# Queries of a retrieval layer from whole float32 weight tiles, the first block of tokens first, and constant matmuls in the norms

## The edit

- The first two query tiles are no longer split: all eight are used whole as float32, and the turned norm is kept as float32 (`Y`) and not split.
- The norm of the last layer is made block by block; that of the first block starts after product 7 of 8 of the output projection, and VectorE's part of product 8 comes in between. Queries and scores of heads 0 to 3 for the first block come before all others (12 products of queries in place of 8, `PRODUCTS`).
- Slots of query tiles 0 to 3 come free after products 5 to 8, so tiles 4 to 7 are loaded then, and no longer after queries 1 to 4.
- The keys lie in another buffer, and the places for gathered rows are visited in another order (`PLACE_OF`).
- `stay_awake` puts 3 matmuls of constants before the turning of the norm in feed-forward layers 1 to 3, and 8 before that of the mixer.

```diff
@@ -219,7 +216,8 @@
                                       bank_full.at(FILLED2[x]), 1, slots=NS - 1))
             got["out"] = plan_out(A["w_out_2"][0], 0, NS - 1)
             wq = A["peer_wq_2"][0].rearrange("(k p) n -> p k n", p=128)
-            got["wq"] = [plan(wq[:, :, j * 256:(j + 1) * 256], (8, 256), query_done.at(j + 1), 1, split=j < WHOLE,
+
+            got["wq"] = [plan(wq[:, :, j * 256:(j + 1) * 256], (8, 256), query_done.at(j + 5), 1, split=False,
                               slots=NS - 1)
                          for j in range(8)]
             return got
...
@@ -446,12 +444,18 @@
                     last = e.transpose(PB[banks[kc]][:, b * 128:b * 128 + 128], src[:, b, kc * 128:(kc + 1) * 128], IDENT)
                 last.then_inc(*turned.up())
 
+        def stay_awake(e, bank, n):
+
+
+            for _ in range(n):
+                e.matmul(PB[bank][:, :], IDENT, CST[:, 0:512], start=True, stop=True)
+
...
@@ -544,6 +548,8 @@
         def ffn_tensor(e, i):
             base = 22 * i
             context = i == 3
+            if i:
+                stay_awake(e, 4, 3)
             turn_tensor(e, F_HN, TURN_FFN)
...
@@ -1027,34 +1033,32 @@
             return PB[(2, 3, 4, 7)[h % 4]][:, (h // 4) * 256:(h // 4) * 256 + 128 * (b + 1)]
 
         def project_out_tensor(e, tiles, x_before):
-            n = 0
-            for j in range(4):
+            for n in range(8):
+                j, b = n // 2, n % 2
                 w = tiles[j]
                 tile_ready(e, w)
-                if j == 0:
+                if n == 0:
                     for x in mm3_arriving(e, [(PB[b][:, 0:256], turned_halves(slice(b * 128, (b + 1) * 128)),
                                                weight_halves(w, slice(0, 256))) for b in range(2)]):
                         x.then_inc(*out_done.up())
-                    n += 2
+                if j == 0:
                     continue
-                for b in range(2):
-                    s = slice(b * 128, (b + 1) * 128)
-                    if n >= 4:
-                        e.wait_ge(x_done.sem, x_before + n - 3)
-                    mm3(e, PB[n % 4][:, 0:256], [(HTH[:, k, s], HTL[:, k, s]) for k in range(8)],
-                        [(w.h[:, k, :], w.l[:, k, :]) for k in range(8)]).then_inc(*out_done.up())
-                    n += 1
-
-        def project_out_vector(e, tiles, gate):
-            for j in range(4):
+                s = slice(b * 128, (b + 1) * 128)
+                if n >= 4:
+                    e.wait_ge(x_done.sem, x_before + n - 3)
+                mm3(e, PB[n % 4][:, 0:256], [(HTH[:, k, s], HTL[:, k, s]) for k in range(8)],
+                    [(w.h[:, k, :], w.l[:, k, :]) for k in range(8)]).then_inc(*out_done.up())
+
+        def project_out_vector(e, tiles, gate, products):
+            for n in products:
+                j, b = n // 2, n % 2
...
                 lows(e, tiles[j])
-                for b in range(2):
-                    bank = PB[(2 * j + b) % 4][:, 0:256]
-                    xv = X[:, b, j * 256:(j + 1) * 256]
-                    e.wait_ge(*out_done.next())
-                    e.tensor_tensor(bank, bank, gate[:, j * 256:(j + 1) * 256], ALU.mult).then_inc(*v_step.up())
-                    e.wait_ge(*v_step.last())
-                    e.tensor_tensor(xv, xv, bank, ALU.add).then_inc(*x_done.up())
+                bank = PB[n % 4][:, 0:256]
+                xv = X[:, b, j * 256:(j + 1) * 256]
+                e.wait_ge(*out_done.next())
+                e.tensor_tensor(bank, bank, gate[:, j * 256:(j + 1) * 256], ALU.mult).then_inc(*v_step.up())
+                e.wait_ge(*v_step.last())
+                e.tensor_tensor(xv, xv, bank, ALU.add).then_inc(*x_done.up())
 
         def project_out_scalar(e, tiles):
             for j in range(4):
...
@@ -1444,6 +1448,7 @@
         OUTS = ((0, 2), (1, 2), (0, 3), (1, 3))
 
         def mixer_tensor(e):
+            stay_awake(e, 5, 8)
             turn_tensor(e, M_HN, TURN_IN)
             tiles = iter(SECOND["in"])
...
@@ -2269,7 +2274,7 @@
             x.then_inc(*oo_done.up())
             mix_turn_vector(e, 1)
             e.wait_ge(*gated.next())
-            project_out_vector(e, SECOND["out"], G1)
+            project_out_vector(e, SECOND["out"], G1, range(7))
...
@@ -2308,7 +2313,7 @@
 
         H2 = [BANK_PAIRS[2 * b + 1][:, :] for b in range(2)]
         KEYT, SC = reg(16, 128), reg(8, 2, 2, 128)
-        KEYS = Region(BIG, reg.at, BIGN)(16, 128)
+        KEYS = Region(HIF, 4 * SLOT, 5 * SLOT)(16, 128)
 
         WK, CD, OH = reg(2, 256), reg(2, 16, 16), reg(4, 16, 16)
         IO16 = reg(16)
@@ -2317,9 +2322,16 @@
         BI, I1, I1F, ID = reg(2, 16), reg(2, 2, 16), reg(4, 16), reg(4, 16)
         IDX = reg(2, 128).bitcast(U32)
         GW, AV = reg(2, 8, 16), reg(2, 128)
-        KEY_BANKS = (4, 5, 6, 7)
-
-        HT_WHOLE = P_HN.rearrange("p b (k t) -> p k b t", t=128)
+        KEY_BANKS = (5, 3, 7, 2)
+
+        Y = HTF[:, 0:4096].rearrange("p (k t) -> p k t", k=8)[:, :, 256:512]
+
+        PRODUCTS = [(j, (b,)) for b in range(2) for j in range(4)] + [(j, (0, 1)) for j in range(4, 8)]
+        QUERIES = len(PRODUCTS)
+        QUERY_BANK = [3, 6] + [k % 2 for k in range(2, QUERIES)]
+        SCORED = {(j, b): k + 1 for k, (j, blocks) in enumerate(PRODUCTS) for b in blocks}
+
+        TURN_BLOCK = [(0, 1, 2, 4, 0, 1, 2, 4), (0, 1, 2, 0, 1, 2, 0, 1)]
...
@@ -2328,29 +2340,26 @@
         DIAG = HTF[:, 4096:4608].rearrange("p (a n) -> p a n", a=4)
 
 
-        PLACES = [(m[:, 4 * SLOT + k * 1024:4 * SLOT + (k + 1) * 1024], 0) for m in (RAW, HIF) for k in range(2)] + \
+        PLACES = [(m[:, 4 * SLOT + k * 1024:4 * SLOT + (k + 1) * 1024], free) for m, free in ((RAW, 0), (HIF, 3))
+                  for k in range(2)] + \
             [(reg(1024), 0) for k in range(2)]
 
-        for m, j_, free in [(HIF, 2, 1), (HIF, 3, 1), (HIF, 4, 1), (HIF, 5, 2)] + [(RAW, x, x + 1) for x in range(4, 8)]:
+        for m, j_, free in [(HIF, x, 1) for x in range(4)] + [(RAW, x, x + 5) for x in range(4, 8)]:
             s_ = SECOND["wq"][j_].slot * SLOT
             assert j_ < 4 or SECOND["wq"][j_].before is SECOND["wq"][j_ - 4]
             PLACES += [(m[:, s_ + k * 1024:s_ + (k + 1) * 1024], free) for k in range(2)]
         NG = len(PLACES)
 
         EARLY = NG - 8
-
-        def place_of(g):
-            return g if g < EARLY else (g - EARLY) % NG
-
-        def visit(g):
-
-            i = place_of(g)
-            return (g - EARLY) // NG + 1 + (i < EARLY) if g >= EARLY else 1
-
-        def before_in_place(g):
-            if g < EARLY or EARLY <= g - EARLY < NG:
-                return None
-            return g - EARLY if g < 2 * EARLY else g - NG
+        PLACE_OF = 2 * [*range(EARLY)] + [*range(EARLY, EARLY + 4)] + [*range(EARLY)] + [*range(EARLY + 4, NG)]
+        while len(PLACE_OF) < 512:
+            PLACE_OF.append(PLACE_OF[-NG])
+
+        VISIT, ROW_BEFORE = [], []
+        for g, i in enumerate(PLACE_OF):
+            there = [x for x in range(max(0, g - NG), g) if PLACE_OF[x] == i]
+            ROW_BEFORE.append(there[-1] if there else None)
+            VISIT.append(VISIT[there[-1]] + 1 if there else 1)
...
@@ -2394,83 +2403,121 @@
...
+                for kc in chunks:
+                    if kc % 2 == 0:
+                        e.wait_ge(*(hn_v if kc % 4 else hn_s).next())
+                    earlier = [i for i in range(kc) if TURN_BLOCK[b][i] == TURN_BLOCK[b][kc]]
+                    if earlier:
+                        arrived_in(b, earlier[-1])
+                    e.transpose(PB[TURN_BLOCK[b][kc]][:, 0:128], P_HN[:, b, kc * 128:(kc + 1) * 128],
+                                IDENT).then_inc(*turned.up())
+
+            def turn_back(b):
+                for k in range(8):
+                    x = e.transpose(PB[2 + 4 * b + k // 4][:, k % 4 * 128:(k % 4 + 1) * 128], Y[:, k, b * 128:(b + 1) * 128],
+                                    IDENT)
                 x.then_inc(*copy_full.up())
-            turn_tensor(e, P_HN, TURN_QUERY)
-
-            def scores(j):
-                e.wait_ge(query_read.sem, j + 1)
-                if j > 1:
-                    e.wait_ge(score_read.sem, j - 1)
-                for b in range(2):
+
+            def scores(n):
+                j, blocks = PRODUCTS[n]
+                e.wait_ge(query_read.sem, n + 1)
+                if n > 1:
+                    e.wait_ge(score_read.sem, n - 1)
+                for b in blocks:
                     for x in range(2):
-                        y = e.matmul(PB[4 + j % 2][:, b * 256 + x * 128:b * 256 + (x + 1) * 128],
-                                     QP[:, j % 2, x, b * 128:(b + 1) * 128], KEYT[:, 2 * j + x, :], start=True, stop=True)
+                        y = e.matmul(PB[4 + n % 2][:, b * 256 + x * 128:b * 256 + (x + 1) * 128],
+                                     QP[:, n % 2, x, b * 128:(b + 1) * 128], KEYT[:, 2 * j + x, :], start=True, stop=True)
```

(219 more changed lines are left out.)

## What the kernel has to compute

```python
def retrieve(xb):                      # xb: 128 tokens, h2 = rms_norm(x) * (1 + sc2) + sh2
    q = (xb @ wq).reshape(PEER_BLOCK, PEER_HEADS, 2, PEER_QDIM // 2)
    s = jnp.einsum('tphq,phkq->tphk', q, keys)
    top_s, top_i = lax.top_k(s, PEER_TOPK)
    cand = top_s[:, :, 0, :, None] + top_s[:, :, 1, None, :]
    best_s, best_c = lax.top_k(cand.reshape(PEER_BLOCK, PEER_HEADS, PEER_TOPK * PEER_TOPK),
                               PEER_TOPK)
    i1 = jnp.take_along_axis(top_i[:, :, 0], best_c // PEER_TOPK, axis=-1)
    i2 = jnp.take_along_axis(top_i[:, :, 1], best_c % PEER_TOPK, axis=-1)
    idx = i1 * PEER_NKEYS + i2
    g = jax.nn.softmax(best_s.astype(jnp.float32), axis=-1).astype(xb.dtype)
    act = jax.nn.gelu(jnp.einsum('tpkd,td->tpk', u_tab[idx], xb), approximate=False)
    return jnp.einsum('tpk,tpkd->td', g * act, v_tab[idx])
```

## Where the time went without the edit

| what | value |
|---|---|
| time, median of 3 runs | 2113.21 us (2107.91 to 2113.35) |
| the profiled execution's own time | 2112.39 us |
| its span | 2110.6 us |
| busy TensorE / VectorE / ScalarE / GpSimd | 88% / 66% / 35% / 26% of the span |
| moved by DMA | 505.53 MB, mean 240 GB/s |
| of it software queue (the gathers) | 268.47 MB |
| mean granted TensorE clock | 0.974 |

### Profiler output for the unedited kernel

The page is one execution under the profiler, slowest core; times in us unless marked ns, Lnnn a source line. Parts: engine busy times, 40 slices in busy tenths (PEclk is TensorE's granted clock), DMA queues, the critical chain, the costliest instruction groups (busy, mean ns, idle before and its releaser), DMA issues. The chain is left out here.

```text
span 2110.6 us, 26854 instructions
## 1 busy us (share of the span) xinstructions
PE 1858.0 (88%) x10502; PEld 1428.3 (68%) x10502; DVE 1389.3 (66%) x2647; ACT 745.8 (35%) x1170; POOL 553.3 (26%) x610
## 2 busy tenths in 40 slices
PE   7999999899999999989998999897777777777776
PEld 6999887899989998769897798686222222222222
DVE  5697554667667755646776576779965756757445
ACT  5333545533453443555234443431111111211111
POOL 0000221000000003200000000006777777777772
PEclk9999999999999999999999999999899999999999
DMA  8675441567566754226663132049999999999996
GB/s 265 203 239 186 132 150 56 167 208 241 183 200 226 245 167 161 82 78 232 211 230 126 60 120 87 21 140 389 409 409 409 409 409 409 409 409 409 410 409 272
DMA packets 260499, 505.53 MB, mean 240 GB/s; under 512 B 12340, under 2 KB 178966, under 8 KB 260374
## 3 DMA queue, kind: packets, MB, share of 16 engines
q1 hardware_dynamic: 186438, 235.29, 33.9%
q0 software_dynamic: 73728, 268.47, 32.0%
q10 hardware_dynamic: 208, 0.06, 0.0%
HBM read 502.72 MB, written 1.05 MB: 239 GB/s over the span
## 5 line engine op out<-in xcount | busy, mean ns | idle before, releaser
L277 DVE TENSOR_TENSOR LOWS<-RAW,HIGH 128x2048 fp32r<-128x2048 f32 (+2 forms) x150 | 345.0, 2310 | 33.4 <-ACT HIGH L265 32.6
L265 ACT ACTIVATE HIGH<-RAW 128x2048 fp32r<-128x2048 f32 (+2 forms) x150 | 287.6, 1925 | 142.5 <-DMA RAW<-in_ffn_w_down 38.1
L286 PE MATMUL PB<-HTR,HIGH 128*128 128x256 f32 (+2 forms) x1088 | 313.9, 288 | 0.0
L287 PE MATMUL PB<-HTR,HIGH 128*128 128x256 f32 (+2 forms) x1088 | 311.7, 286 | 0.0
L288 PE MATMUL PB<-HTR,LOWS 128*128 128x256 f32 (+2 forms) x1088 | 311.2, 286 | 0.0
L2458 PE MATMUL PB<-RAW,HTF 128*128 128x512 f32 x432 | 211.8, 616 | 80.8 <-DMA RAW<-in_peer_v,BIG 51.9
L2458 PE MATMUL PB<-HIF,HTF 128*128 128x512 f32 x440 | 216.3, 615 | 73.0 <-DMA HIF<-in_peer_v,BIG 54.5
L2731 POOL DMA_INDIRECT RAW<-in_peer_u,BIG x111 | 104.6, 943 | 566.9 <-DVE BIG L2521 533.3
L2458 PEld LDWEIGHTS PB<-RAW,HTF 128*128 128x128 f32 x432 | 75.3, 192 | 217.0 <-issue 112.9
L2702 ACT ACTIVATE HTF<-CST,BIG 128x128 f32<-128x128 f32 x240 | 91.6, 398 | 368.5 <-PE PB L2458 354.5
L2458 PEld LDWEIGHTS PB<-HIF,HTF 128*128 128x128 f32 x440 | 75.5, 190 | 212.6 <-ACT HTF L2702 114.4
(11 more groups left out here) (400 smaller groups left out, 4082.3 us busy)
## 6 DMA issues: line engine op xcount, KB each, us to landing
RAW<-in_ffn_w_gate SPq DMA_DIRECT2D x32, 1024.0 KB, 6.2
RAW<-in_ffn_w_up SPq DMA_DIRECT2D x32, 1024.0 KB, 6.8
RAW<-in_ffn_w_down SPq DMA_DIRECT2D x32, 1024.0 KB, 5.3
RAW<-in_w_in SPq DMA_DIRECT2D x23, 1120.0 KB, 5.8
RAW<-in_w_mod SPq DMA_DIRECT2D x20, 1024.0 KB, 5.3
BIG<-in_ffn_w_gate SPq DMA_DIRECT2D x12, 1024.0 KB, 6.4
BIG<-in_ffn_w_up SPq DMA_DIRECT2D x12, 1024.0 KB, 8.9
BIG<-in_ffn_w_down SPq DMA_DIRECT2D x12, 1024.0 KB, 5.4
```

Source lines behind the costliest of these rows:

```text
L265: e.activation(u.h, u.raw, ACT.Copy).then_inc(*high_done.up())
L277: e.tensor_tensor(u.l, u.raw, u.h.bitcast(F32), ALU.subtract).then_inc(*low_done.up())
L286: e.matmul(o, lh, rh, start=k == 0, stop=False)
L287: e.matmul(o, lh, rl, start=False, stop=False)
```

## Timing with the edit

Slower: a run takes 0.66% more time than it did.

The changed kernel takes 2124.06 us (median of 10 runs, 2118.97 to 2129.24) beside 2111.0 us for the kernel before: a ratio of 1.0066, 95% interval 1.005 to 1.0082. (One of the ten runs of the kernel before took 4600.78 us; it counts in the median of 2111.0 us and not in the ratio.) The changed kernel is slower by 0.66%, where 2102 us and a gain were forecast. The profiled execution took 2129.15 us.

The account below looks back on a forecast made before the run. The prediction took DMA, full with gathers at 409 GB/s, to set the end; -12 us (earlier first gather), +5 us (query tiles behind it) and -4 us (constant matmuls) gave -11 us, so 2102 us, range 2094 to 2109.

Parts of the forecast that it names:

- The first gather 12 us earlier: Between the last addition to x and selection: first score about 6 us after that addition, 12 us saved.
- Two query tiles more are loaded behind the first gather, 5 us: Query tiles 4 and 5, before fetched in idle DMA time, fall behind the first gather: 2.1 MB, 5 us back.
- Constant matmuls, 4 us: Before four norms, matmuls fill TensorE's idle time and keep its clock up: 1 to 1.5 us each at most, 4 us.
- the time is the moment of the first gather, the bytes moved from then on, and an unchanged tail: From the first gather on, DMA sets the end: 512 gathers, 268.47 MB, 656 us at 409 GB/s, not shortened.
- The rival: Early gathers wait on later tile loads and new place order; queue empty some 15 us, 2117 us; chance of slower 0.05.

## Afterwards

### Why the prediction was wrong

The main cause: VectorE waits 33.1 us for one exp of ScalarE that stands behind all queries in ScalarE's program. While it waits it frees no place for a gathered row; GpSimd, the engine that sends out the gathers, stands still for 27.5 us, and the DMA queue, which was full, lacks 21.8 us of work. With that exp moved ahead of the last four query products, and nothing else, the changed kernel took 2104.6 us in place of 2124.1 us, beside 2112.0 us for the kernel before. The 33 us have two parts: VectorE comes to the exp some 12 us earlier than before while the chain of queries ahead of the exp does not get shorter, and late query tiles make that chain 20.5 us longer.

The forecast was a sum of three terms, -12 us, +5 us and -4 us, on the assumption that the time from the first gather on is bytes at full rate.

- **The first gather 12 us earlier: right.** It started at 1411.66 us and not at 1423.35, 11.7 us earlier. From the last addition to x to the first step of selection it took 8.2 us in place of 18.9 (starts at 1393.49 and 1401.65 us); the forecast had counted 12 us saved on a path of 18.5 from the addition's end. The path gave 10.7 us; the other 1.0 us is that x was ready earlier in this execution. The five edited kernels take 8.2 us for the path too.
- **Two query tiles more are loaded behind the first gather, 5 us: right as a price in bytes.** The two terms give -11.7 + 5.1 = -6.6 us. With the exp moved, the queue lacks only 1.5 us from 1430 to 1500 us, and the median is 7.5 us below that of the kernel before, the profiled span 4.1 us. That time, 2104.6 us, lies in the forecast range of 2094 to 2109 us.
- **Constant matmuls, 4 us: too much.** They were to keep TensorE's clock up over its idle time before four norms. Two of the four show a gain. At the mixer's norm TensorE sat idle for 7.3 us before, and its granted clock was 0.50 (1.2 GHz) from 1150 to 1157 us; with the constant matmuls it stays at 1.00 (2.4 GHz), and from the first transpose to the tenth matmul behind them it takes 4.13 us and not 5.40: 1.3 us. At the norm near 387 us the 16 transposes took 2.90 us and not 3.47. At the norms near 583 and 947 us they ran at the same pace in both kernels, 12 in 1.53 us, so there was nothing to win. That is 1.9 us in all. Up to the last addition to x the kernel after is 0.95 us ahead, and it was 0.84 us ahead at 211 us, before the first constant matmul. This comparison settles nothing: the same code reaches that addition up to 5.5 us apart in different executions. No run has the constant matmuls alone.
- **The step that failed: "the time is the moment of the first gather, the bytes moved from then on, and an unchanged tail".** It took a full queue for granted. The queue is full only as long as VectorE frees places, and VectorE's first softmax needs ScalarE, which first has to copy all queries. (Even before the change the rate was 388 to 404 GB/s from 1430 to 1450 us, where the forecast read 398 to 410, and 409 only from 1450 us on; that is under 1 us.) In the kernel before, the exp came just in time: VectorE arrives when it ends. Its timeline:

```profile
1467.28 0.19 DVE L2559 TENSOR_REDUCE SM<-BIG 128x2 f32<-128x32 f32 x1 [0.19 <-ACT BIG L2716]
```

  Starting the gathers 11.7 us earlier brings VectorE there 12.8 us earlier (1454.3 us), while the query chain did not get shorter. With no late tile at all the chain from the last addition to x to the last copy of scores took 71.8 us, beside 71.3 us before the change; VectorE still waited 13.2 us, and the kernel took 2104.8 us. With the exp moved as well it took 2093.8 us. Both kernels move 4.2 MB less, which is some 10 us of their gain. The rest of the 33 us is the late tiles: with them the chain takes 92.3 us, and the last copy of scores ends at 1485.8 us, 20 us later than before.
- **The rival was named, with too small a chance and half the mechanism.** The forecast had it that the later loads and the new order of places could leave the queue empty for some 15 us, for 2117 us; it gave a slower kernel 0.05 and ended its range at 2109 us. It was 21.8 us and 2124.1 us. It did not name the exp, nor how slowly a query tile comes in beside gathers. A tile was priced by its bytes, 2.6 us, and took 12.3 us. Tiles 4 to 7 were asked for between 1419.13 and 1432.9 us, and the last was there at 1473.6. With two heads ahead in place of four, the tiles were asked for 5.7 to 12.0 us earlier, at 1407.1 us the first and at 1427.2 us the last (3.1 us of it because the whole execution was ahead by that much). Nothing waited for them, the queue lacked 4.3 us, and the kernel took 2102.8 us.
- **The order of the places had no term in the sum.** With the old order put back the kernel took 2116.1 us, 8 us less: the queue lacked 12.2 us and not 21.8. In the new order the gather of row 34 (counted from 0) depends on VectorE's read of row 16, while VectorE is the engine that waits.

The account closes within 2 us: -11.7 (first gather) + 5.1 (bytes) + 21.8 (empty queue) = +15.2 us; the profiled spans differ by 16.8 us, the medians by 13.1.

### What to carry to other kernels

When a stream that was full starts earlier, follow what feeds and frees it for the first few tens of microseconds: every engine in the loop that frees buffers must be early too, and a short instruction that stands behind a long unrelated chain in its engine's program sets the pace of all. A wait of 0.2 us in the profile before is not slack but a tie, and whatever is moved ahead of it turns it into a wait. In this kernel a load that shared the DMA engines with gathers had to be priced by packets and not by bytes: 12.3 us and not 2.6 us for 1 MB.

### What the runs showed of the hardware

The two DMA queues shared the engines by packets and not by bytes. While tiles 4 to 7 came in beside the gathers, the DMA view of the kernel after, from 1440 to 1470 us, shows (packets, MB, share):

```profile
q0 software_dynamic: 2543, 9.25, 79.0%
q1 hardware_dynamic: 2530, 2.56, 24.5%
```

Both queues moved about as many packets, 2543 and 2530. With the exp moved it was 2542 and 2540 in the same stretch, with the old order of places 2119 and 2117 from 1440 to 1465 us. Packets of the gathers hold 3.6 KB on average (9.25 MB / 2543), those of the tiles 1.0 KB. So the tiles got 2.56 MB in 30 us, 85 GB/s, and a tile of 1.05 MB takes 12.3 us, as the spacing of TensorE's waits showed. Together the two queues moved 394 GB/s; the gathers alone moved 409.

The Trainium skill, "DMA: Bandwidth & Descriptors", section "Queues, rings and completion order", says that each engine takes turns between the queues that have work, and switches at packet boundaries. The nearly equal counts of this trace (2543 and 2530) agree with that. The page puts several descriptors into one packet, and no run here shows how long a turn is.
